# Delaying an expert's down products and scatter behind the next expert's gate-and-up products

**Profile.** One profiled execution on the slowest core, in us unless ns is written; L12 is line 12 of the kernel. 1 busy time (PEld: TensorE's weight loads), 2 busy tenths in 40 slices (PEclk: granted clock), 3 DMA queues, 4 the chain that ended last, 5 costly groups with the idle time before them and its releaser, 6 DMA issues.

```text
span 1437.1 us, 17302 instructions
## 1 busy us (share of the span) xinstructions
PE 1382.9 (96%) x6860; PEld 734.2 (51%) x6860; DVE 435.0 (30%) x1058; ACT 219.2 (15%) x481; POOL 34.5 (2%) x35
## 2 busy tenths in 40 slices
PE   9999999999999999999999999989999999999996
PEld 8888888888888543333333333323333333333332
DVE  4688555441100231221231131112211131112213
ACT  2444222221000011111111011001110011001111
POOL 0000010010000000000000000000000000000000
PEclk9999999999999999999999999999999999999999
DMA  8462424232846599999999999999999999999995
GB/s 302 140 228 95 152 88 144 77 122 74 312 157 276 201 373 406 429 425 428 428 428 428 428 430 429 427 429 429 427 429 430 429 427 429 430 428 428 429 429 219
DMA packets 59143, 474.76 MB, mean 330 GB/s; under 512 B 19024, under 2 KB 23520, under 8 KB 29280
## 3 DMA queue, kind: packets, MB, share of 16 engines
q1 hardware_dynamic: 57008, 472.37, 79.7%
q10 hardware_dynamic: 2096, 1.84, 0.4%
HBM read 471.56 MB, written 2.64 MB: 330 GB/s over the span
## 4 chain that ended last, share of the span: by engine, by line
PE 70%; DMA 27%; DVE 2%; ACT 1%; issue 0%; POOLq 0%; SPq 0%; POOL 0%; DVEq 0%
PE PS L1003 19%; DMA ring<-moe_gu 14%; PE PS L599 13%; DMA late<-moe_gu 12%; PE PS L1027 10%; PE PS L709 4%; PE PS L744 3%; PE PS L980 3%; PE PS L946 3%; PE PS L699 2%; PE PS L897 2%; PE PS L952 2%; PE PS L722 1%; PE PS L657 1%; PE PS L796 1%; PE PS L782 0%
## 5 line engine op out<-in xcount | busy, mean ns | idle before, releaser
L1003 PE MATMUL PS<-ring,cqk 128*64 128x512 f32 x1520 | 343.8, 596 | 30.2 <-DMA ring<-moe_gu 30.2
L1003 PEld LDWEIGHTS PS<-ring,cqk 128*64 128x64 f32 x1520 | 104.3, 137 | 262.3 <-issue 200.0
L1840 DVE TENSOR_SCALAR og<-PS 128x512 f32<-128x512 f32 x32 | 22.1, 692 | 685.2 <-PE PS L1003 685.2
L599 PE MATMUL PS<-xnT,ring 128*128 128x256 f32 x896 | 206.1, 381 | 0.0
L599 PEld LDWEIGHTS PS<-xnT,ring 128*128 128x128 f32 x896 | 166.0, 190 | 21.4
L1027 PE MATMUL PS<-ring,cv 128*64 128x512 f32 x768 | 171.4, 595 | 0.0
L1003 PE MATMUL PS<-late,cqk 128*64 128x512 f32 x528 | 120.8, 596 | 10.1 <-DMA late<-moe_gu 9.7
L1027 PEld LDWEIGHTS PS<-ring,cv 128*64 128x64 f32 x768 | 53.0, 137 | 101.3 <-issue 95.9
L1273 ACT ACTIVATE thv<-og 128x512 f32<-128x512 f32 x32 | 20.2, 630 | 530.7 <-DVE og L1840 530.7
L1826 DVE TENSOR_TENSOR h<-h,PS 128x512 f32<-128x512 f32 x132 | 81.9, 682 | 8.2 <-PE PS L980 8.1
L1003 PEld LDWEIGHTS PS<-late,cqk 128*64 128x64 f32 x528 | 36.2, 137 | 90.4 <-issue 70.4
(11 more groups left out here) (253 smaller groups left out, 1153.6 us busy)
## 6 DMA issues: line engine op xcount, KB each, us to landing
ring<-moe_gu SPq DMA_DIRECT2D x95, 2048.0 KB, 31.5
ring<-moe_down SPq DMA_DIRECT2D x48, 2048.0 KB, 35.3
late<-moe_gu SPq DMA_DIRECT2D x33, 2048.0 KB, 31.5
late<-moe_down SPq DMA_DIRECT2D x16, 2048.0 KB, 35.3
ring<-w_gdn SPq DMA_DIRECT2D x20, 1024.0 KB, 6.8
ring<-w_rg SPq DMA_DIRECT2D x8, 1024.0 KB, 9.8
ring<-w_gates SPq DMA_DIRECT2D x8, 1024.0 KB, 4.9
ring<-w_bg SPq DMA_DIRECT2D x8, 1024.0 KB, 4.8
```

The lines of the kernel that those rows point to most:

```text
L599: ins = mm(PS[:, bank_, t * T:(t + 1) * T], ring4[:, slot, t, k, :], xnT[:, k, :], start=(k == 0), stop=(k == KT - 1))
L1003: ins = mm(PS[half * CAP:(half + 1) * CAP, bank_, :], lhsT, rhs, start=(k == 0), stop=(k == KT - 1))
L1840: v.tensor_scalar(eg_, bank(0), LIMIT, None, ALU.min).then_inc(*S.ends("g", it))
```

**Timings so far.**

- median of 3 runs: 1440.28 us (1438.44 to 1440.42)
- the profiled execution's own time: 1438.96 us
- its span in the profile: 1437.1 us
- TensorE busy: 1382.9 us, 96% of the span
- VectorE, ScalarE busy: 435.0 us (30%), 219.2 us (15%)
- DMA over the span: 474.76 MB, mean 330 GB/s
- chain that ended last: PE 70%, DMA 27%, DVE 2%, ACT 1%
- experts' stage: from 512.40 us to the end

**Computes.**

```python
logits = xt @ router_w + router_b
top_vals, top_idx = lax.top_k(logits, 4)
gates = softmax(top_vals)
...
gu = xb @ w_gu[e] + b_gu[e]            # 1024 -> 2048
gate, up = gu[:, :1024], gu[:, 1024:]
gate = minimum(gate, 7.0); up = clip(up, -7.0, 7.0)
hid = (up + 1.0) * (gate * sigmoid(1.702 * gate))
y_block = hid @ w_down[e] + b_down[e]  # 1024 -> 1024
...
y = zeros.at[row_tok].add(y_rows * row_w)
```

**Change tried.** A turn of TensorE now runs the gate-and-up products of expert e, then the down products of e-1, then gather, scatter of e-1, and the transposes of tokens, hidden values and scatter matrix. The first turn has no down products, and those of the last expert stand behind the loop. Pieces are fetched in that order: gate-and-up of 0, of 1, down of 0, gate-and-up of 2, down of 1, and so on. The product with the bias moves from the second to the third place. Two turns now stand ahead of the loop and two behind it, where before four stood ahead; `last_round` is the number of passes less one, computed beside the number of passes.

```diff
+        def gate_up_at(p, k, first=False):
+            return k // 2 if first else NPIECE * p - 2 + k // 2
+        def down_at(p, f):
+            return NPIECE * p + 2 + f // 4
+        def part(i):
+            if i < 4:
+                return 0, i
+            e, k = 1 + (i - 4) // NPIECE, (i - 4) % NPIECE
+            return (e, k) if k < 4 else (e - 1, k)
...
-                (s, lap), e, k = spot(i, r), (ROUND * r + i // NPIECE) % NE, i % NPIECE
+                (s, lap), (e, k) = spot(i, r), part(i)
+                e = (ROUND * r + e) % NE
...
+            for half in range(2):
+                s, lap = spot(n - 2 + half, last_round)
+                sp.wait_ge(piece_used[s], lap)
+                sp.dma_start(piece(s), one(down_rows[NE - 1:NE, half])).then_inc(piece_loaded[s], 16)
...
-            def turn(r, p):
+            def down(r, at):
+                for f in range(FT):
+                    s, lap = spot(at(f), r)
+                    if f % 4 == 0:
+                        pe.wait_ge(piece_loaded[s], 16 * (lap + 1))
+                    for half in range(2):
+                        ins = mm(PS[half * CAP:(half + 1) * CAP, DN, :], hidT[:, f % 4, f // 4, :],
+                                 piece(s)[:, (f % 4) * D + half * 512:(f % 4) * D + (half + 1) * 512],
+                                 start=(f == 0), stop=(f == FT - 1))
+                    if f % 4 == 3:
+                        ins.then_inc(piece_used[s], 1)
+
+            def turn(r, p, first=False):
...
                 pe.wait_ge(onehot_ready, it + 1)
-                pe.wait_ge(E_act.sem, E_act.before + it * len(E_act.names) - 1)
-                for k in (0, BIAS, *range(1, KT)):
-                    s, lap = spot(p * NPIECE + k // 2, r)
+                if first:
+                    pe.wait_ge(*E_act0.past("ST"))
+                else:
+                    pe.wait_ge(E_act.sem, E_act.before + it * len(E_act.names))
+                for k in (0, 1, BIAS, *range(2, KT)):
+                    s, lap = spot(gate_up_at(p, k, first), r)
...
+                if not first:
+                    down(r, lambda f: down_at(p, f))
                 pe.wait_ge(*E_dve.past("S1", it))
                 gather().then_inc(*E_pe.ends("gather", it))
-                pe.wait_ge(E_act.sem, E_act.before + it * len(E_act.names))
+                if not first:
+                    pe.wait_ge(*E_act.past("Y", it))
                 pe.wait_ge(E_dve.sem, E_dve.before + it * len(E_dve.names))
                 scatter(E_pe, it)
+                pe.wait_ge(*A_.past("xg", it))
+                tiles_turned(XG, xgs, E_pe, "trX", it)
                 pe.wait_ge(*E_dve.past("hid", it))
                 tiles_turned(DN, ehid, E_pe, "trH", it)
-                pe.wait_ge(*E_act.past("xg", it))
-                tiles_turned(XG, xgs, E_pe, "trX", it)
...
-                pe.wait_ge(*E_act.past("hidT", it))
-                for f in range(FT):
...
-            for p in range(ROUND):
-                turn(0, p)
-            with pe.Fori(1, n_rounds) as r:
-                for p in range(ROUND):
+            turn(0, 0, True)
+            turn(0, 1)
+            with pe.Fori(0, last_round) as r:
+                for p in range(2, 2 + ROUND):
                     turn(r, p)
+            for p in range(2, ROUND):
+                turn(last_round, p)
             pe.wait_ge(E_act.sem, E_act.before + n_rounds * (ROUND * len(E_act.names)))
+            down(last_round, lambda f: ROUND * NPIECE - 2 + f // 4)
+            pe.wait_ge(*L_act.past("Y"))
```

More of the change, by code:

```diff
@@ L206, in build @@
         nf = sb("nf", [P, KT])
-        loops = sb("loops", [P, 1], I32)
+        loops = sb("loops", [P, 2], I32)
         PS = ctx.enter_context(nc.psum_tensor("PS", [P, 8, 512], F32))
@@ L309, in build @@
                       + [c + "0" for c in CHOICE] + ["h11", "posm0", "ev3", "ms1", "hw11"]
-                      + [c + "1" for c in CHOICE] + ["posm1", "cmax", "c64", "c128", "c192", "csum", "csum2", "loops",
+                      + [c + "1" for c in CHOICE] + ["posm1", "cmax", "c64", "c128", "c192", "csum", "csum2", "rounds", "loops",
                                                      "exs", "sum", "rec", "gate0", "gate1"])
         E_pe0 = Steps(sem("e_pe"), ["gather", "trX"])
-        E_pe = Steps(E_pe0.sem, ["gather", "scatter0", "scatter1", "trH", "trX", "trS"], before=2)
+        E_pe = Steps(E_pe0.sem, ["gather", "scatter0", "scatter1", "trX", "trH", "trS"], before=2)
         E_act0 = Steps(sem("e_act"), ["xg", "xT", "ST"])
-        E_act = Steps(E_act0.sem, ["th", "xg", "hidT", "xT", "ST", "Y"], before=3)
+        E_act1 = Steps(E_act0.sem, ["th", "xg", "xT", "hidT", "ST"], before=3)
+        E_act = Steps(E_act0.sem, ["th", "Y", "xg", "xT", "hidT", "ST"], before=2)
         E_dve0 = Steps(sem("e_dve"), ["S0", "S1", "SG0", "SG1", "next"])
@@ L319, in build @@
                       before=5)
+        L_act = Steps(sem("l_act"), ["Y"])
         L_pe, L_dve = Steps(sem("l_pe"), ["scatter0", "scatter1"]), Steps(sem("l_dve"), ["y0", "y1", "y2", "y3"])
@@ L545, in _ @@
             n = ROUND * NPIECE
-            for i in range(EXTRA + 1, n):
+            for i in range(EXTRA + 1, n - 2):
                 fill_piece(i, 0)
             sp.wait_ge(*O_dve.past("loops"))
-            n_rounds = sp.value_load(loops[0:1, 0:1], min_val=NE // ROUND, max_val=4 * NE // ROUND)
-            with sp.Fori(0, n_rounds - 1) as r:
-                for i in range(n, 2 * n):
+            last_round = sp.value_load(loops[0:1, 1:2], min_val=NE // ROUND - 1, max_val=4 * NE // ROUND - 1)
+            with sp.Fori(0, last_round) as r:
+                for i in range(n - 2, 2 * n - 2):
                     fill_piece(i, r)
+            for half in range(2):
+                s, lap = spot(n - 2 + half, last_round)
+                sp.wait_ge(piece_used[s], lap)
+                sp.dma_start(piece(s), one(down_rows[NE - 1:NE, half])).then_inc(piece_loaded[s], 16)
             out_v = out.rearrange("(n p) d -> n p d", p=P)
@@ L973, in _ @@
             n_rounds = pe.value_load(loops[0:1, 0:1], min_val=NE // ROUND, max_val=4 * NE // ROUND)
+            last_round = pe.value_load(loops[0:1, 1:2], min_val=NE // ROUND - 1, max_val=4 * NE // ROUND - 1)
             pe.wait_ge(bgu_loaded, 32)
@@ L982, in scatter @@
                     ins.then_inc(*steps.ends(f"scatter{n}", r))
-            def turn(r, p):
+            def down(r, at):
[10 more added lines that the diff above has]
+            def turn(r, p, first=False):
                 it = ROUND * r + p
+                A_ = E_act1 if first else E_act
                 pe.wait_ge(onehot_ready, it + 1)
-                pe.wait_ge(E_act.sem, E_act.before + it * len(E_act.names) - 1)
-                for k in (0, BIAS, *range(1, KT)):
-                    s, lap = spot(p * NPIECE + k // 2, r)
+                if first:
[4 more added lines that the diff above has]
+                    s, lap = spot(gate_up_at(p, k, first), r)
                     if k != BIAS and k % 2 == 0:
@@ L1268, in _, with turn @@
             n_rounds = act.value_load(loops[0:1, 0:1], min_val=NE // ROUND, max_val=4 * NE // ROUND)
-            def turn(r, p):
+            last_round = act.value_load(loops[0:1, 1:2], min_val=NE // ROUND - 1, max_val=4 * NE // ROUND - 1)
+            def turn(r, p, first=False):
                 it = ROUND * r + p
+                S = E_act1 if first else E_act
                 act.wait_ge(*E_dve.past("g", it))
-                A(eth, eg_, ACT.Tanh, scale=0.5 * ALPHA).then_inc(*E_act.ends("th", it))
+                A(eth, eg_, ACT.Tanh, scale=0.5 * ALPHA).then_inc(*S.ends("th", it))
+                if not first:
+                    s, lap = spot(down_at(p, FT - 1), r)
+                    act.wait_ge(piece_used[s], lap + 1)
+                    A(Y, bank(3), ACT.Copy, scale=0.5).then_inc(*S.ends("Y", it))
@@ L1274, in turn @@
                 act.wait_ge(*E_pe.past("gather", it))
-                A(xgs, bank(2), ACT.Copy).then_inc(*E_act.ends("xg", it))
+                A(xgs, bank(2), ACT.Copy).then_inc(*S.ends("xg", it))
+                act.wait_ge(*E_pe.past("trX", it))
+                A(flat(cqk[:, :, :]), bank(2), ACT.Copy).then_inc(*S.ends("xT", it))
                 act.wait_ge(*E_pe.past("trH", it))
-                A(flat(cv[:, :, :]), bank(3), ACT.Copy).then_inc(*E_act.ends("hidT", it))
-                act.wait_ge(*E_pe.past("trX", it))
@@ L1279, in turn @@
-                A(flat(cqk[:, :, :]), bank(2), ACT.Copy).then_inc(*E_act.ends("xT", it))
+                A(flat(cv[:, :, :]), bank(3), ACT.Copy).then_inc(*S.ends("hidT", it))
                 act.wait_ge(*E_pe.past("trS", it))
[L1281 to L1289, removed]
-                    turn(r, p)
+                A(flat(ST), PS[:, 0, 0:T], ACT.Copy).then_inc(*S.ends("ST", it))
+            turn(0, 0, True)
+            turn(0, 1)
+            with act.Fori(0, last_round) as r:
```

(21 more changed lines are left out.)

**Estimate beforehand.** The prediction took the DMA stream of weights, not TensorE, to bound the kernel. To 1440.3 us it added 1.8 us of stream hole and 1.0 us at the end: 1443.1 us, range 1439.0 to 1447.0.

**Outcome.** About level: a run takes 0.28% more time than it did.

| | before | after |
|---|---|---|
| median | 1440.24 us (8 runs, 1438.44 to 1442.54) | 1443.93 us (8 runs, 1441.84 to 1446.05) |
| ratio to before | | 1.0028, 95% interval 1.0018 to 1.0038 |
| span of the profiled execution | 1437.1 us | 1440.5 us |
| TensorE busy | 1382.9 us | 1377.1 us |
| DMA moved | 474.76 MB | 474.77 MB |

The kernel became 0.28% slower. TensorE's busy time fell a little, so the added time is idle, not work.

What follows compares the result with a forecast made beforehand.

Steps and rivals of the forecast that it cites:

- the joint: TensorE, between its last transposes and the next gate-and-up product: idle about 1.0 us per expert, making its turn 28.0 us.
- DMA sets the pace: Experts' stage: weights need 29.4 us per expert, TensorE 26.99 us, so anything hidden inside TensorE's turn is worth nothing.
- The stream of weights: Hole in the third expert's turn: buffer release 2.0 us later, less 0.2 us, so 1.8 us more hole, shifting the rest.
- the 0.2 us: Third expert's turn: the bias product moves behind the first buffer release, taking 0.2 us off that release's 2.0 us delay.
- The tail: TensorE's work behind the last wait for a piece: keeps its products and gains 1.0 us.
- The way out that was named: First turns hide their added idle time, having no down product to reorder; the hole stays as it is, 1441 us.

**Why the prediction was right, and which of its terms were off.**

The main cause of the outcome is one wait of TensorE between its last transposes and the next products, called the joint here. The down products used to run there. Now nothing covers the time until VectorE has made the next expert's one-hot row, which stands last in VectorE's turn, behind the add to h and behind the next scatter matrix, which may be built only once the last transposes have read the old one. TensorE idles about 1.2 us in each of 31 turns. With the new order kept and that wait taken away the kernel took 1.0007 of the time before (95% interval 0.9999 to 1.0016) instead of 1.0028 (1.0018 to 1.0038). With only that wait added to the old order it took 1.0023 (1.0015 to 1.0032).

- That DMA sets the pace, so that what happens inside TensorE's turn counts for little: right, as far as it was tested. Weights stream at 428 GB/s before and 429 after, which is 29.4 us per expert; a turn of 26.99 or 28.21 us is below that. 37.2 us of new idle time lengthened the span by 3.4 us. That a shorter turn gains nothing was not tested: no kernel had one, and with the joint taken away the turn was 27.01 us. The Trainium skill (Perfetto Trace Analysis, section Roofline) puts the 16 DMA engines of a single core at about 435 GB/s in total; the trace agrees, with 428 to 429 GB/s.
- The joint was forecast at 1.0 us. It measured 1.01 us in the first turn and 1.22 us later, a turn of 28.2 us where 28.0 was forecast. The estimate ended with the one-hot row itself; in the second turn 0.27 us more pass between its end (561.76 us) and TensorE's next product (562.03 us), in the first turn 0.06 us.
- The stream of weights was forecast to lose 1.8 us: the queue stands still in the third expert's turn until TensorE releases a buffer, and that release was to come two joints of 1.0 us later, less 0.2 us because the bias product moves behind it. The mechanism held and the term was too small. Counted from the start of the first gather, the piece that ends this hole was issued at 35.86 us before and 38.12 us after, 2.26 us later. That is the two joints, 1.01 and 1.22 us; nothing is seen of the 0.2 us. The last wait for a piece came 2.44 us later, and the remaining 0.2 us fall behind this release, where a hole of 0.4 us appears at 595 to 600 us. With the wait added to the first two turns of the old order the same piece was issued 2.47 us later and the stream was 2.2 us longer; with the wait in all later turns the piece was not issued later, and still the stream was 0.7 us longer, with a hole of 0.6 us at 594 to 600 us. So looking at one hole only missed a part, and that part lies behind it.
- A hole of 1.3 us that wasn't there before also appears at 530 to 545 us. It adds nothing to this sum: TensorE waits for no weights up to 566 us, and the queue stands still again until TensorE's release. Nor can it be put down to the joint: with the joint taken away in the new order it is 1.7 us, and with the joint in the old order 1.0 us.
- The tail, TensorE's work behind the last wait for a piece, was forecast to gain one joint, 1.0 us. It gained 0.76 us: the down products behind the loop wait 0.75 us for the scatter matrix's copy but not for the one-hot row. Where both waits stood ahead of them, in the old order, the tail grew by 1.03 us.
- The terms sum to 2.8 us forecast (1.8 and 1.0) and 3.2 us read in the trace (2.4 and 0.8): one was too small and the other too large, which is luck for the sum. The medians differ by 3.7 us. 1443.93 us lies within 1439.0 to 1447.0. The chances did not tell much apart: 0.43 for a time within 0.2% of that before, 0.44 for slower by more.
- The way out that was named, the first turns hiding their joints, did not happen: they idled 1.01 and 1.22 us.

Left open: with the wait taken away the stream and the tail together are still 1.1 us longer than before in the trace, and the ratio's interval reaches from nothing to 0.16%. In the tail 0.48 us of it is a wait for the turned hidden values; the 0.6 us of the stream have no shown cause. That the hole at 530 to 545 us comes from the first turn having no down products, so that buffers are released at other moments, is a guess that was not tested.

**What to carry to other kernels.**

Reordering an engine's work to cover one latency uncovers another: list what each group of products now has directly ahead of it, and which short chains on other engines it must wait for. In a stage that a stream of transfers limits, as here, idle time of the computing engine costs where the queue has run dry for want of a free buffer, here in the first four turns, and behind the last transfer. Of several holes the last one counts: a hole in front of it costs nothing by itself, as the queue has to wait for the later release anyway (with the joint taken away a new hole of 1.7 us left that release within 0.14 us), while what is lost at the last hole is not made up, since the stream is the limit from there. So look at the release that ends each hole and at all idle time of the computing engine ahead of it, and then ask whether a later turn opens one more hole.

**What the runs showed of the hardware that was not expected.**

Two waits of 1.24 and 1.22 us at 533 and 561 us, added alone, are still seen as 2.2 us at 1411 us, while 30 such waits in all later turns cost about 1.6 us together (0.3 to 2.7 us).

The joint repeated almost alike in all 31 turns. The Trainium skill (Perfetto Trace Analysis, section Optimization Strategy) says that the same gap repeating on the engine that should be saturated can mean too little SBUF or PSUM for the next tile. The trace doesn't show that as what ended the wait: the copy that empties the shared PSUM bank ended at 561.50 us, and VectorE's one-hot row at 561.76 us. Turning the scatter matrix into another PSUM bank, together with an earlier one-hot row, took the turn from 28.21 to 27.01 us; neither was changed alone.

The group of products right behind the transposes takes 0.2 us more: gate-and-up products went from 14.90 to 15.12 us as they moved there, and down products from 7.07 to 6.87 us as they left. The transposes have another tile shape (128 by 128, the products 128 by 64); that this is the reason was not tested.
